# Convolution matrices by column halves, a plain f32 memory unit, and scores interleaved with a memory product

## The diff under test

The two convolution units are stored and loaded as column halves of 1 MB, each with a landing semaphore of its own, and every product takes all 256 tokens as its moving side. VectorE gates two channel blocks as soon as the first column halves are multiplied, and starts their taps there. The unit mem_kv0 is no longer split but multiplied in plain f32. The key bias is held on two groups of 64 partitions, zero outside 8 rows of each, and the bias product of a head uses the same partition half as its scores. The product of mem_kv2 is written as a generator of eight steps, and one step is issued behind each pair of heads of the scores. VectorE's taps and splits are put in a new order, and the mem load moves behind the convolution units.

```diff
+BY_COLUMNS = ("conv_g", "conv_a")
...
-    parts = [by_partition(inputs[w][0][r:r + k * P, c:c + n], k).reshape(-1) for _, w, r, k, c, n in first + second]
+    parts = [by_partition(inputs[w][0][r:r + k * P, c:c + n], k) for _, w, r, k, c, n in first + second]
+    parts = [a.reshape(P, KT, 2, 256).transpose(0, 2, 1, 3) if unit[0] in BY_COLUMNS else a for a, unit in zip(parts, first + second)]
+    parts = [a.reshape(-1) for a in parts]
...
-        log_f, key_bias = decay[0:HEADS, 0:256], decay[0:HEADS, 256:512]
+        log_f, key_bias = decay[0:HEADS, 0:256], decay[:, 256:512]
...
-        mem_high, mem_rest = grid(parts_of_page[8][:, :], KT), grid(parts(11), KT)
+        mem_high, mem_rest = [grid(parts_of_page[n][:, :], KT) for n in (8, 9)]
...
-        split_stages = {"mixer": ["q", "k", "v"] + [f"mem_kv{c}" for c in range(4)],
+        split_stages = {"mixer": ["q", "k", "v"] + [f"mem_kv{c}" for c in range(1, 4)],
...
+        def column_half(name, c):
+
+            at = unit_at[name][1] * SLOT + c * PAGE
+            return ring[:, at:at + PAGE]
...
-                def split_token_major(name, tag, high, rest, between=None):
+                def token_steps(name, tag, high, rest):
 
                     banks = [open_bank(f"{tag}{t}") for t in range(TT)]
                     for h in range(2):
-                        if h and between:
-                            between()
                         pairs = part_pairs(name, h, high, rest)
                         for t in range(TT):
                             for k in range(4):
                                 for n, (w, v) in enumerate(pairs):
                                     mm = nc.tensor.matmul(banks[t], v[:, 4 * h + k, t * P:t * P + P], w[:, k, :],
                                                           start=h + k + n == 0, stop=h == 1 and k == 3 and n == 2)
+                                if k == 1:
+                                    yield
                             if h:
                                 close_bank(mm, f"{tag}{t}")
-                        if h == 0:
-                            half_used(mm, name)
+                            elif t:
+                                half_used(mm, name)
+                            yield
                     unit_last_fill[name] = f"{tag}1"
+
+                def split_token_major(name, tag, high, rest, between=None):
+
+                    for n, _ in enumerate(token_steps(name, tag, high, rest)):
+                        if n == 3 and between:
+                            between()
...
-                def scores(blk):
+                def scores(blk, beside=None):
...
-                                    mm = nc.tensor.matmul(banks[odd][:, j * nk:j * nk + nk], ident[0:HEADS, h:h + 1].to_broadcast([HEADS, P]),
-                                                          key_bias[:, 0:nk], start=False, stop=True)
+                                    own = slice(64 * odd, 64 * odd + 64)
+                                    mm = nc.tensor.matmul(banks[odd][:, j * nk:j * nk + nk], ident[own, 64 * odd + h:64 * odd + h + 1].to_broadcast([64, P]),
+                                                          key_bias[own, 0:nk], start=False, stop=True)
                                     if j == per - 1:
                                         close_bank(mm, names[odd])
+                            if beside:
+                                next(beside, None)
...
-                normed_half("mixT", 0, 1)
-                half_turned("mixT", 0)
-                feature_pair(["conv_g", "conv_a"], xT, lambda: normed_half("mixT", 1, 2), lambda: half_turned("mixT", 1))
+                for t in range(TT):
+                    normed_half("mixT", t, t + 1)
+                for t in range(TT):
+                    half_turned("mixT", t)
+                for c in range(2):
+                    for name in BY_COLUMNS:
+                        pe.wait_ge(sem(f"half_landed{2 * unit_at[name][1] + c}"), 16)
+                        w = grid(column_half(name, c), KT)
+                        bank = open_bank(f"{name}{c}")
+                        for half in range(2):
+                            for k in range(KT):
+                                mm = nc.tensor.matmul(bank[:, half * T:half * T + T], w[:, k, half * P:half * P + P], xT[:, k, :],
+                                                      start=k == 0, stop=k == KT - 1)
+                        close_bank(mm, f"{name}{c}")
+                        unit_last_fill[name] = f"{name}{c}"
...
-                for c in range(2):
-                    split_feature_major(f"mem_kv{c}", f"mem_k{c}", mem_high, mem_rest)
-
-                pe.wait_ge(sem("key_bias_ready"), 1)
+                feature_major("mem_kv0", "mem_k0", memT)
+                split_feature_major("mem_kv1", "mem_k1", mem_high, mem_rest)
+
+                pe.wait_ge(sem("key_bias_ready"), 2)
                 drained_by(pe, "q0", "q1", "k0", "k1", "v0", "v1")
+                dense = token_steps("mem_kv2", "mem_v0", mem_high, mem_rest)
                 for blk in blocks1:
-                    scores(blk)
-                split_token_major("mem_kv2", "mem_v0", mem_high, mem_rest)
+                    scores(blk, dense)
+                next(dense, None)
...
-                for h in range(2):
-                    split_rest("mixer", 0, h)
-                step(V.memset(z[:, :, 0:TAPS - 1], 0.0))
-
-                for f in range(2):
+                step(V.memset(z[:, :, 0:TAPS - 1], 0.0), wait=False)
+                step(V.memset(key_bias, 0.0))
+
+                def gated_channels(f):
                     drained_by(dve, f"conv_g{f}")
                     bank = filled_by(dve, f"conv_a{f}")
                     for cb in (2 * f, 2 * f + 1):
                         ins = V.scalar_tensor_tensor(out=z[:, cb, TAPS - 1:ZW], in0=bank[:, (cb % 2) * T:(cb % 2) * T + T],
                                                      scalar=col("b_glu", cb), in1=glu[:, cb, :], op0=ALU.add, op1=ALU.mult)
                     drain(ins, f"conv_a{f}", wait=True)
-
-                for cb in range(4):
-                    step(V.tensor_scalar(conv[:, cb, :], z[:, cb, 0:T], tap(0, cb), col("b_dw", cb), ALU.mult, ALU.add), wait=False)
-
-                def convolve(taps):
+                    for cb in (2 * f, 2 * f + 1):
+                        step(V.tensor_scalar(conv[:, cb, :], z[:, cb, 0:T], tap(0, cb), col("b_dw", cb), ALU.mult, ALU.add), wait=False)
+
+                def convolve(taps, blocks=range(4)):
                     for w in taps:
-                        for cb in range(4):
-                            dve.wait_ge(sem("dve_step"), counts["dve_step"] - 3)
+                        for cb in blocks:
+                            dve.wait_ge(sem("dve_step"), counts["dve_step"] - len(blocks) + 1)
                             ins = V.scalar_tensor_tensor(out=conv[:, cb, :], in0=z[:, cb, w:w + T], scalar=tap(w, cb),
                                                          in1=conv[:, cb, :], op0=ALU.mult, op1=ALU.add)
                             step(ins, "conv_ready" if w == TAPS - 1 and cb == 3 else "dve_step", wait=False)
 
-                convolve(range(1, 3))
+                gated_channels(0)
+                for h in range(2):
+                    split_rest("mixer", 0, h)
+                convolve(range(1, 11), range(2))
+                gated_channels(1)
+                convolve(range(1, 8), range(2, 4))
                 split_rest("mixer", 1, 0)
-                convolve(range(3, 5))
-                split_rest("mixer", 1, 1)
+                convolve(range(8, 11), range(2, 4))
                 for f in range(2):
                     bank = filled_by(dve, f"q{f}")
                     drain(V.tensor_copy(qT1[:, 2 * f:2 * f + 2, :], grid(bank, 2)), f"q{f}")
-                convolve(range(5, 8))
+                split_rest("mixer", 1, 1)
+                convolve(range(11, 13))
                 split_rest("mixer", 2, 0)
+                convolve(range(13, 15))
...
-                convolve(range(10, 11))
-                split_rest("mixer", 3, 0)
-                convolve(range(11, 12))
+                convolve(range(15, 16))
...
-                step(V.tensor_scalar(key_bias, tmp[:, 3, :], -(HEAD_DIM ** 0.5), None, ALU.mult), "key_bias_ready")
-                convolve(range(12, 14))
+                for start in (0, 64):
+                    step(V.tensor_scalar(key_bias[start:start + HEADS, :], tmp[:, 3, :], -(HEAD_DIM ** 0.5), None, ALU.mult),
+                         "key_bias_ready", wait=False)
+                split_rest("mixer", 3, 0)
+                convolve(range(16, 18))
                 split_rest("mixer", 3, 1)
-                convolve(range(14, 18))
+                convolve(range(18, 22))
+
+                def memory_keys(c, f):
+                    bank = filled_by(dve, f"mem_k{c}{f}")
```

(69 more changed lines are left out.)

## The program it belongs to

```python
def conformer_conv(u, b_glu, w_dw, b_dw, ln_g, ln_b):
    u = u + b_glu
    a, gate = jnp.split(u, 2, axis=-1)
    z = a * jax.nn.sigmoid(gate)
    zp = jnp.pad(z, ((0, 0), (CONV_WIDTH - 1, 0), (0, 0)))
    z = lax.conv_general_dilated(zp, w_dw[:, None, :], window_strides=(1,), padding='VALID',
                                 dimension_numbers=('NWC', 'WIO', 'NWC'),
                                 feature_group_count=D_CONV) + b_dw
    z = layernorm(z, ln_g, ln_b)
    return jax.nn.silu(z)

def parallel_mixer(h, w_in, b_forget, b_glu, w_dw, b_dw, conv_ln_g, conv_ln_b, attn_out_g, w_out):
    B, S, _ = h.shape
    proj = h @ w_in
    def heads(t):
        return t.reshape(B, S, ATTN_HEADS, HEAD_DIM).transpose(0, 2, 1, 3)
    q = heads(proj[..., OFF_Q:OFF_K])
    k = heads(proj[..., OFF_K:OFF_V])
    v = heads(proj[..., OFF_V:OFF_F])
    log_f = jax.nn.log_sigmoid((proj[..., OFF_F:OFF_C] + b_forget).astype(jnp.float32))
    log_f = log_f.transpose(0, 2, 1)
    attn = forgetting_attention(q, k, v, log_f)
    attn = attn.transpose(0, 2, 1, 3).reshape(B, S, D_ATTN)
    attn = rmsnorm(attn, attn_out_g)
    conv = conformer_conv(proj[..., OFF_C:], b_glu, w_dw, b_dw, conv_ln_g, conv_ln_b)
    return jnp.concatenate([attn, conv], axis=-1) @ w_out

def memory_cross_attention(h, mem_n, w_mq, w_mkv, w_mo):
    B, S, _ = h.shape
    q = (h @ w_mq).reshape(B, S, MEM_HEADS, MEM_HEAD_DIM)
    kv = mem_n @ w_mkv
    k, v = jnp.split(kv, 2, axis=-1)
    k = k.reshape(B, -1, MEM_HEADS, MEM_HEAD_DIM)
    v = v.reshape(B, -1, MEM_HEADS, MEM_HEAD_DIM)
    s = jnp.einsum('bshd,bmhd->bhsm', q, k).astype(jnp.float32) / math.sqrt(MEM_HEAD_DIM)
    p = jax.nn.softmax(s, axis=-1).astype(v.dtype)
    o = jnp.einsum('bhsm,bmhd->bshd', p, v).reshape(B, S, D_MODEL)
    return o @ w_mo

...
    x = x + parallel_mixer(rmsnorm(x, norm_mix_g), ...)
    x = x + memory_cross_attention(rmsnorm(x, norm_mem_g), rmsnorm(mem, mem_norm_g), w_mq, w_mkv, w_mo)
    x = x + hierarchical_moe(...)
```

## Where the time went without the edit

| what | value |
| --- | --- |
| median of 3 runs | 1356.42 us (1355.18 to 1357.05) |
| span of the profiled execution | 1355.8 us |
| TensorE products, busy | 1154.6 us (85%) |
| TensorE weight loads, busy | 851.2 us (63%) |
| VectorE, busy | 667.1 us (49%) |
| ScalarE, busy | 439.9 us (32%) |
| read from HBM | 330.43 MB, 244 GB/s over the span |

### One profiled run, no edit

The page is one execution under the profiler, slowest core; times in us unless marked ns, Lnnn a source line. Parts: engine busy times, 40 slices in busy tenths (PEclk is TensorE's granted clock), DMA queues, the critical chain, the costliest instruction groups (busy, mean ns, idle before and its releaser), DMA issues.

```text
span 1355.8 us, 16993 instructions
## 1 busy us (share of the span) xinstructions
PE 1154.6 (85%) x7264; PEld 851.2 (63%) x7264; DVE 667.1 (49%) x1043; ACT 439.9 (32%) x624; POOL 17.9 (1%) x20
## 2 busy tenths in 40 slices
PE   6999999896676666757667989999999999999987
PEld 6977889741221212212116978888888989998855
DVE  3799854621010000101006687975678865664473
ACT  1343633300000000000004646543476624554342
POOL 0000000000000000000003000000000000000000
PEclk9997999988887887879778989999989999999998
DMA  9533285499999999999992643444434044545420
GB/s 354 187 125 125 68 351 202 152 390 429 428 426 427 429 427 428 428 427 429 428 424 86 208 140 124 156 128 152 187 134 178 23 177 175 185 181 192 161 113 31
DMA packets 27149, 332.61 MB, mean 245 GB/s; under 512 B 3152, under 2 KB 3424, under 8 KB 4928
## 3 DMA queue, kind: packets, MB, share of 16 engines
q1 hardware_dynamic: 26048, 328.47, 61.2%
q0 software_dynamic: 1024, 3.02, 0.8%
HBM read 330.43 MB, written 1.05 MB: 244 GB/s over the span
## 4 chain that ended last, share of the span: by engine, by line
PE 52%; DMA 31%; DVE 12%; ACT 2%; issue 2%; SPq 0%; DVEq 0%; ACTq 0%
DMA ring<-in_w_gate 12%; PE ps L552 11%; DMA ring<-in_w_down 10%; PE ps L571 9%; PE ps L624 9%; DMA ring<-in_w_up 7%; PE ps L1212 6%; PE ps L656 4%; DVE parts L1345 2%; PE ps L887 2%; DMA ring<-in_units 2%; PE ps L1039 2%; DVE arena L1406 2%; PE ps L708 1%; ACT parts L2112 1%
## 5 line engine op out<-in xcount | busy, mean ns | idle before, releaser
L1345 DVE TENSOR_TENSOR parts<-ring,parts 128x2048 fp32r<-128x2048 f32 x72 | 164.3, 2289 | 113.6 <-ACT parts L2112 113.2
L2112 ACT CAST parts<-ring 128x2048 fp32r<-128x2048 f32 x72 | 136.8, 1905 | 157.2 <-PE ps L552 61.8
L571 PE MATMUL ps<-parts 128*128 128x512 f32 x768 | 180.4, 394 | 0.6 <-DVE parts L1345 0.6
L552 PE MATMUL ps<-parts 128*128 128x256 f32 x1440 | 176.6, 285 | 4.6 <-DVE parts L1345 4.6
L552 PEld LDWEIGHTS ps<-parts 128*128 128x128 f32 x1440 | 175.0, 193 | 5.4 <-issue 3.0
L571 PEld LDWEIGHTS ps<-parts 128*128 128x128 f32 x768 | 144.7, 190 | 31.8 <-issue 2.0
L1655 DVE TENSOR_TENSOR arena<-arena,ps 128x512 f32<-128x512 f32 x32 | 22.0, 687 | 260.4 <-PE ps L924 260.3
L887 PE MATMUL ps<-ring,arena 128*32 128x512 f32 x640 | 93.9, 717 | 62.2 <-DMA ring<-in_w_gate 39.3
L624 PE MATMUL ps<-parts 128*128 128x512 f32 x576 | 139.4, 402 | 5.1 <-DVE parts L1361 4.7
L624 PEld LDWEIGHTS ps<-parts 128*128 128x128 f32 x576 | 110.7, 194 | 28.8 <-DVE parts L1361 4.9
L887 PEld LDWEIGHTS ps<-ring,arena 128*32 128x32 f32 x640 | 19.6, 120 | 132.6 <-issue 50.3
(11 more groups left out here) (350 smaller groups left out, 1356.2 us busy)
## 6 DMA issues: line engine op xcount, KB each, us to landing
ring<-in_units SPq DMA_DIRECT2D x36, 2048.0 KB, 8.2
ring<-in_w_gate SPq DMA_DIRECT2D x20, 2048.0 KB, 45.7
ring<-in_w_up SPq DMA_DIRECT2D x20, 2048.0 KB, 45.1
ring<-in_units SPq DMA_DIRECT2D x35, 1024.0 KB, 5.3
ring<-in_w_down SPq DMA_DIRECT2D x17, 2048.0 KB, 45.6
arena<-in_w_down SPq DMA_DIRECT2D x12, 2048.0 KB, 45.1
arena<-in_w_gate SPq DMA_DIRECT2D x10, 2048.0 KB, 45.4
arena<-in_w_up SPq DMA_DIRECT2D x8, 2048.0 KB, 45.2
```

Source lines behind the costliest of these rows:

```text
L552: mm = nc.tensor.matmul(banks[f][:, half * T:half * T + T], w[:, k, at:at + P], v[:, 4 * h + k, :], start=h + half + k + n == 0, stop=h + ...
L571: mm = nc.tensor.matmul(banks[t], v[:, 4 * h + k, t * P:t * P + P], w[:, k, :], start=h + k + n == 0, stop=h == 1 and k == 3 and n == 2)
L1345: step(V.tensor_tensor(rest_half(name, h), split_half(name, h), w_high[stage][h].bitcast(F32), ALU.subtract), f"{stage}_rest_ready", wait= ...
L2112: step(S.copy(w_high[stage][h], split_half(name, h)), f"{stage}_high_ready", wait=False)
```

## A guess before measuring

It took TensorE as nearly always busy, with VectorE's tap chain setting some of its starts. Plus 12.7, minus 1, minus 10.4 and plus 6.5 came near plus 7.5 us: 1363.5 us, range 1355 to 1371.

## Measured

Run time stayed within half a per cent, down by 0.48%.

The changed kernel takes 1350.03 us (median of 4 runs, 1348.95 to 1351.01) against 1355.8 us before (4 runs): a ratio of 0.9952, interval 0.9938 to 0.9966. It is faster by about 6 us; 7.5 us slower was forecast.

The account below looks back on a forecast made before the run.

Parts of the forecast that it names:

- the price of the plain unit: mem_kv0 in plain f32: 128 records at 226 ns, 29.0 us against 16.3 us as a split unit, plus 12.7 us.
- The four terms of the forecast: Plain mem_kv0 plus 12.7, convolution minus 1, scores with dense product minus 10.4, softmax chain plus 6.5: near plus 7.5 us.
- The convolution stage: Convolution products: equal work, but smaller loads and both token halves per product end it about 1 us earlier.
- Scores and dense product: Interleaved at clock 1.0 with some bias overlap: scores 16.8 to about 8.5 us, dense product 13.33 to 11.2; minus 10.4 us.
- The chain behind the scores: Softmax to conv centring, less hidden by the dense product: closes 16 to 17 us behind its end, not 9.8; plus 6.5 us.
- Taps moved earlier don't shorten this chain: VectorE's earlier taps leave the chain from softmax to conv centring as long as before; no gain was counted for them.
- The way to the end: Products behind this stage follow it in order, so a shift passes to the kernel's end one for one.

## Afterwards

### Why the prediction was wrong

**The main cause of the gain.** The change was forecast to cost 7.5 us and gained about 6. VectorE's order, more than TensorE's work, set the time before. Its taps ran until 131.7 us, and the softmax started right behind them:

```profile
128.56 3.25 DVE L1406 SCALAR_TENSOR_TENSOR arena<-arena,cols 128x256 f32<-128x256 f32 x8
131.72 0.28 DVE L1329 CUSTOM_DVE_ANT_0 arena<-ps,consts 128x128 f32<-128x128 f32 x1
```

With the column halves the first channel blocks are gated and tapped while TensorE still multiplies the others. The column halves, with both token halves in each product, the new load order and VectorE's new order but nothing else of the change (memory unit split, scores first, bias on 8 rows), measured a ratio of 0.9964, interval 0.9953 to 0.9975 (1351.4 us against 1356.7): about 5 of the 6 us. In that trace the softmax starts at 119.1 us:

```profile
119.12 0.30 DVE L1358 CUSTOM_DVE_ANT_0 arena<-ps,consts 128x128 f32<-128x128 f32 x1
```

TensorE's waits of 1.93 and 1.12 us for VectorE's splits ahead of memory products are gone, and the last memory product starts 8.0 us earlier, 5.0 of them counted from the end of the convolution products. No run has the early taps without the column halves and the new load order, so how the gain divides between VectorE's earlier work and the earlier end of the convolution products is not shown. What the other three parts of the change do nearly cancels (from the fourth row on, each row adds to the one above it):

| kernel | ratio to the kernel before | last scores end, us | softmax ends, us | last memory product starts, us | the same, from the end of the convolution products |
| --- | --- | --- | --- | --- | --- |
| before | 1 | 131.0 | 136.8 | 155.8 | 109.5 |
| bias halves alone | 0.9992 (0.9979 to 1.0005) | 119.1 | 136.2 | 153.7 | 108.3 |
| columns and early taps only | 0.9964 (0.9953 to 0.9975) | 123.1 | 124.2 | 147.8 | 104.5 |
| the same, and bias halves | 0.9908 (0.9877 to 0.9939) | 111.7 | 124.2 | 141.7 | 98.4 |
| the same, and the plain unit | 0.9895 (0.9875 to 0.9916) | 116.8 | 124.7 | 143.6 | 97.3 |
| the same, and interleaved (the change) | 0.9952 (0.9938 to 0.9966) | 127.0 | 128.8 | 147.5 | 103.6 |

The columns of times are of one execution each, and these differ by up to 3 us in when the convolution products end; the last column takes that out. The step to the plain unit is within the noise. "Bias halves" are the two bias products of a head pair, each on 64 partitions of its own.

**The step that failed: the price of the plain unit.** The forecast gave one plain f32 unit 128 records at 226 ns, 29.0 us. The price of a record was about right (13.6 us for 64 from the unit's start to the next one's, 213 ns), the count was not: 128 records are the two convolution units together. One unit is 32 products (2 column pairs, 2 halves, 8 depths) of two records each, and in the changed kernel it spanned 13.5 us (83.7 to 97.2 us). So the term was not plus 12.7 us against the 16.3 us that the split unit had spanned, waits included, but minus 2.8. This one term is 15.5 us off. The four terms of the forecast, 12.7, minus 1, minus 10.4 and 6.5, add up to 7.8 us; with this one put right they give minus 7.7 us, near 1348.7 us, beside the measured 1350.0. That closeness is in part luck, as the misses of 1.4 and 0.9 us told below lie in opposite directions. A check stood in the forecast itself: it counted 256 records of 128 columns, which become 128 of 256, for two units, and then gave all 128 to one.

**The convolution stage.** One microsecond of earlier end was forecast, 2.4 us were seen (46.4 to 43.9 us). That is within the spread of executions: the kernels that share this stage with the changed one ended it at 43.1 to 46.3 us.

**Scores and dense product: minus 10.4 us forecast, 10.5 us measured, and interleaving was not needed for it.** From the first scores to the end of the dense product (the memory unit issued among or behind them) it was 30.0 us before and is 19.5 us now. The forecast let interleaving hold the clock and the halves add some overlap. But with the bias halves and the scores issued first, all scores took 5.4 us at a granted clock of 1.00, and the dense product 11.18 us, 16.6 us together. With 8-row bias products the same order spent 16.9 us on the scores, at a clock of 0.52 in 110 to 120 us; with 8 rows but interleaved the clock stayed at 1.00 and the sum was 23.7 us. So either part keeps the clock, and the halves alone do it in the shorter time. The Trainium skill, "TensorE: Matmul & The Clock Gate", Part 3 (Packing small matmuls — row/col tiling), says that products on different row groups of the array run concurrently. This trace agrees: two bias products of 8 shared rows, 256 columns each, took 1.05 us, two on their own 64 rows 0.53 us. The Trainium skill says in the same page, under "Why this matters for your kernels", that a product over 32 rows takes as long as one over 128. This trace agrees nearly: the four records of a pair over 8 rows took 0.26 us each (1.05 us for 4), records over 128 rows and as many columns 0.23 us (3.62 us for 16).

**The chain behind the scores: plus 6.5 us forecast, plus 7.4 us measured.** The forecast had the mechanism. The softmax needs the last scores, and behind it come exponentials, a rounding, two splits, copies and the centring; from the softmax's end that chain was 17.3 us before and is 17.1 us now. Before, the dense product covered much of it; interleaved, it is used up when the chain begins, and TensorE stands idle for 5.95 us. What the forecast did not draw from this is that interleaving loses more than it wins: it moves the last scores from 116.8 to 127.0 us. With the scores first and all else as changed the kernel took 1342.7 us (ratio 0.9895), and the chain 15.8 us: interleaving costs about 7 us of the change. The chain's length is not fixed: it was 21.8 us with the columns and early taps only, where the slow scores let the dense product end at 136.1 us, 12 us behind the softmax.

**"Taps moved earlier don't shorten this chain"** was true of these two kernels, and the forecast took it for the whole worth of the move. The taps set where the chain starts. The forecast counted TensorE's work before the scores and left out that VectorE, at 10.00 of 10 us in four windows from 90 to 130 us, held the softmax back to 131.7 us. The mended sum comes near without it because TensorE's slow scores ended at 131.0 us, 0.7 us ahead of that: TensorE's own sum and VectorE's led to the same place. That TensorE alone did not set the time is shown by the bias halves alone, on the kernel before: they freed 12 us of TensorE and moved the time by a ratio of 0.9992, with an interval that holds 1. The same edit on top of the early taps moved it from 0.9964 to 0.9908.

**Relief of VectorE as a reason for the plain unit,** which the forecast doesn't name, isn't borne out either. Split again, with early taps and the scores interleaved, it brought no wait back and the kernel took 1345.9 us (ratio 0.9929, 0.9907 to 0.9952), against 0.9952 (0.9938 to 0.9966) with it plain; the unit took 2.1 us less of TensorE. With the scores first, where VectorE is the limit again, plain and split were even (0.9895 and 0.9908, intervals overlapping).

**The way to the end.** That a shift passes on one for one held roughly: 8.3 us at the last memory product, 7.7 us between the spans of the two profiled executions, 5.8 us between the medians. In between it is 6.2 us (the product at 192.9 us before starts at 186.7), since a clock that fell behind an idle time of 2.00 us stretched 24 records from 5.73 to 7.08 us; the later part of the two spans wasn't followed in detail.

### What to carry to other kernels

Where two engines end at nearly the same place (here taps at 131.7 us, scores at 131.0), relief of the one that isn't the limit shows nothing by itself and much once the other is relieved: the bias halves moved the ratio by 0.0008 on the kernel before and by 0.0056 behind the early taps. Look for the second limit before a part is priced or dropped. Interleaving a short product that others wait for with a long one that nothing waits for delays the first and uses up the cover of its successors: put the short one first, and keep the long one as cover. Count records from a group in the trace that has the same loops, not from a neighbour with two units in it.

### What the runs showed of the hardware

Two products with few rows on the same rows follow each other, at full length; moved to separate halves of 64 partitions, with zeros in the rows not used, they overlap (1.05 to 0.53 us a pair of 256 columns, 0.64 to 0.32 us one of 128).

With 8-row bias products in sequence the granted clock fell to 0.50 to 0.52, its lower level of 1.2 GHz, though the profile showed TensorE busy for 10.00 of 10 us; with 64-row halves in the same order it stayed at full. So "busy" in the profile did not tell whether the clock would stay; what in the shorter and denser scores kept it up, these runs don't separate.

The second half of x lands at a time that differs between executions: TensorE's second group of transposes started at 10.4 to 13.3 us in six executions that share the new load order, and the convolution products followed 3.0 us behind it in each. Since every convolution product now takes both token halves, this spread reaches the end of that stage; the kernel before started them at 14.5 and 14.3 us in two executions, on the landing of the first weights.
